# A hybrid decoder layer on eight cores: who adds the last expert rows, and how the program ends

## The edit

Rows 122 to 127 are split now, no longer 120 to 127. VectorE adds rows 113, 115, 117, 119 and 121 whole, as they land (`DVE_WHOLE`); TensorE sums the other rows up to 120 whole, then left halves 122, 124 and 126 (`PE_FIRST`) and right half 122 (`PE_SECOND`). VectorE adds left halves 123, 125, 127 and right halves 123 to 127. Each bank of y has its own semaphore (`half_summed`): VectorE adds the left sum after its left halves, and the right sum after right half 126. The first split of the turned h stands after right half 125. ScalarE makes diagonals for TensorE's rows alone (`PE_ROWS`). The gates of the last head and coefs(14) move in between the dots of the last head. `STAY_WARM` is 5. The first part of the output is stored from ScalarE's queue. The closing Block is opened with `no_gpsimd_drain=True`.

```diff
--- before.py
+++ after.py
@@ -1094,8 +1094,13 @@
     GATE_LO_AFTER = (3, GROUP + 3)
 
 
-    SPLIT = range(SEL - GROUP, SEL)
-    WHOLE = range(SPLIT.start)
+    SPLIT = range(SEL - 6, SEL)
+    DVE_WHOLE = range(SEL - 2 * GROUP + 1, SPLIT.start, 2)
+    PE_WHOLE = [j for j in range(SPLIT.start) if j not in DVE_WHOLE]
+    PE_FIRST, PE_SECOND = SPLIT[::2], SPLIT[:1]
+    DVE_FIRST = [j for j in SPLIT if j not in PE_FIRST]
+    DVE_SECOND = [j for j in SPLIT if j not in PE_SECOND]
+    PE_ROWS = [*PE_WHOLE, *PE_FIRST]
     ident, eps = const["ident"], const["eps"]
     square, ssq, mean, root, rstd, act_t = (norms[n] for n in ("square", "ssq", "mean", "root", "rstd", "act_t"))
     squared, rooted, rstd_ready, wide_ready, projected, h_ready, h_step = (
@@ -1175,8 +1180,8 @@
     s_out = [b[:, 0:KEYS] for b in s_bank]
 
     CHOOSE_PARTS, SCORES_FROM = 19, 8
-    SUMS_AT = len(SPLIT) - 2
-    STAY_WARM = 8
+    SPLIT_LO_AT, SECOND_SUM_AT = DVE_SECOND[2], DVE_SECOND[3]
+    STAY_WARM = 5
     GATE_COLS = [slice(0, 3 * P), slice(3 * P, 6 * P), slice(6 * P, D)]
     OUT_COLS = [GATE_COLS[0], slice(GATE_COLS[0].stop, D)]
     gained = mixed[:, OUT_COLS[0]]
@@ -1208,6 +1213,7 @@
     coef_ready = tl.sem("coef_ready")
     diag_ready = tl.sem("diag_ready")
     summed = tl.sem("summed")
+    half_summed = tl.sems("half_summed", 2)
     sig_ready = tl.sem("sig_ready")
     part_ready = tl.sem("part_ready")
     xn_ready = tl.sem("xn_ready")
@@ -1238,9 +1244,8 @@
         for c in range(PEER_HEADS):
             if c not in projected_first:
                 load_query(c)
-        for n in range(2):
-            sp.wait_ge(scaled_ready[n], 1)
-            sp.dma_start(out_dram[:, OUT_COLS[n]], scaled[:, OUT_COLS[n]]).then_inc(stored, 16)
+        sp.wait_ge(scaled_ready[1], 1)
+        sp.dma_start(out_dram[:, OUT_COLS[1]], scaled[:, OUT_COLS[1]]).then_inc(stored, 16)
         sp.wait_ge(stored, 32)
 
     def gpsimd(pool):
@@ -1283,7 +1288,7 @@
             u_row(j)
             for i in range(v_issued(j - 1), v_issued(j)):
                 v_whole(i)
-        for i in range(SEL - LAG, WHOLE.stop):
+        for i in range(SEL - LAG, SPLIT.start):
             v_whole(i)
         pool.wait_ge(experts_ready, 2 * PEER_HEADS + 1)
         for n in range(2):
@@ -1344,10 +1349,11 @@
 
         def diagonals(g):
             act.wait_ge(coef_ready, g + 1)
-            for j in range(g * GROUP, (g + 1) * GROUP):
-                if j >= DIAGS:
-                    act.wait_ge(summed, j - DIAGS + 1)
-                act.mul(diag[:, j % DIAGS, :], ident[:], coef[:, j:j + 1]).then_inc(diag_ready, 1)
+            for n, j in enumerate(PE_ROWS):
+                if j // GROUP == g:
+                    if n >= DIAGS:
+                        act.wait_ge(summed, n - DIAGS + 1)
+                    act.mul(diag[:, n % DIAGS, :], ident[:], coef[:, j:j + 1]).then_inc(diag_ready, 1)
 
         def gate_weights_hi(k):
             act.mul(w["gate_hi"][:, k, :], w["gate"][:, k, :], w["row_gains"][:, 2, k:k + 1]).then_inc(gate_hi_ready, 1)
@@ -1361,7 +1367,8 @@
                 act.copy(ple[:], joined(wide[:])).then_inc(ple_ready, 1)
             if i == PEER_HEADS - 1:
                 activate(2 * i + 1)
-                diagonals(2 * i)
+                for g in (2 * i, 2 * i + 1):
+                    diagonals(g)
                 break
             diagonals(2 * i)
             if i == PEER_HEADS - 2:
@@ -1402,6 +1409,8 @@
         act.wait_ge(gained_ready, 1)
         act.wait_ge(rstd_ready, LAST + 1)
         act.mul(scaled[:, OUT_COLS[0]], gained, rstd[:, LAST, 0:1]).then_inc(scaled_ready[0], 1)
+        act.wait_ge(scaled_ready[0], 1)
+        act.dma_start(out_dram[:, OUT_COLS[0]], scaled[:, OUT_COLS[0]]).then_inc(stored, 16)
 
     def vector(dve):
         chain = Chain(dve, step)
@@ -1584,13 +1593,18 @@
                         choose(i + 2, part)
                 if i and k == GROUP - 1:
                     coefs(2 * i - 1)
+                    if i == PEER_HEADS - 1:
+                        gates(i)
+                if i == PEER_HEADS - 1 and k == GROUP + 1:
+                    coefs(2 * i)
                 if i == PEER_HEADS - 1 and k in GATE_LO_AFTER:
                     for g in GATE_SPLIT[GATE_LO_AFTER.index(k)]:
                         gate_weights_lo(g)
             if i + 2 == PEER_HEADS - 1:
                 half_experts()
-            gates(i)
-            coefs(2 * i)
+            if i < PEER_HEADS - 1:
+                gates(i)
+                coefs(2 * i)
         coefs(GROUPS - 1)
 
         def split_lo(n):
@@ -1603,33 +1617,34 @@
         h_chain = Chain(dve, h_step)
         h_chain.n = 2
 
-        def add_row(j, n):
-
-            return dve.scalar_tensor_tensor(out=h[:, halves[n]], in0=v_row(j, halves[n]), scalar=coef[:, j:j + 1],
-                                            in1=h[:, halves[n]], op0=ALU.mult, op1=ALU.add)
+        def add_row(j, cols):
+
+            return dve.scalar_tensor_tensor(out=h[:, cols], in0=v_row(j, cols), scalar=coef[:, j:j + 1],
+                                            in1=h[:, cols], op0=ALU.mult, op1=ALU.add)
 
         def add_sum(n):
 
             return dve.tensor_tensor(h[:, halves[n]], h[:, halves[n]], y[:, n, :], ALU.add)
 
-        for n, j in enumerate(SPLIT):
-            if n == SUMS_AT:
-                dve.wait_ge(summed, WHOLE.stop)
-                add_sum(1)
-                h_chain.step(add_sum(0))
+        for j in DVE_WHOLE:
             dve.wait_ge(v_loaded[j % V_RING], 16 * (j // V_RING + 1))
+            h_chain.step(add_row(j, slice(0, D)))
+        for j in DVE_FIRST:
+            dve.wait_ge(v_loaded[j % V_RING], 16 * (j // V_RING + 1))
+            h_chain.step(add_row(j, halves[0]))
+        dve.wait_ge(half_summed[0], 1)
+        add_sum(0).then_inc(h_ready, 1)
+        for j in DVE_SECOND:
+            dve.wait_ge(v_half_loaded[j - SPLIT.start], 16)
             if j < SPLIT[-1]:
-                h_chain.step(add_row(j, 0))
+                h_chain.step(add_row(j, halves[1]))
             else:
-                add_row(j, 0).then_inc(h_ready, 1)
-        for n, j in enumerate(SPLIT):
-            dve.wait_ge(v_half_loaded[n], 16)
-            if j < SPLIT[-1]:
-                h_chain.step(add_row(j, 1))
-            else:
-                add_row(j, 1).then_inc(h_ready, 1)
-            if n == 1:
+                add_row(j, halves[1]).then_inc(h_ready, 1)
+            if j == SPLIT_LO_AT:
                 split_lo(0)
+            if j == SECOND_SUM_AT:
+                dve.wait_ge(half_summed[1], 1)
+                h_chain.step(add_sum(1))
         split_lo(1)
         whole_norm(PLE_NORM)
 
@@ -1693,13 +1708,24 @@
                               start=(k == 0), stop=(k == PLE // P - 1))
         q.then_inc(ple_out, 1)
 
-        for j in WHOLE:
-            pe.wait_ge(diag_ready, j + 1)
+        def sum_row(i, half, last=False):
+            j = PE_ROWS[i]
+            return pe.matmul(y[:, half, :], diag[:, i % DIAGS, :], v_row(j, halves[half]), start=(i == 0), stop=last)
+
+        for i, j in enumerate(PE_ROWS):
+            pe.wait_ge(diag_ready, i + 1)
             pe.wait_ge(v_loaded[j % V_RING], 16 * (j // V_RING + 1))
-            for n in range(2):
-                q = pe.matmul(y[:, n, :], diag[:, j % DIAGS, :], v_row(j, halves[n]), start=(j == 0),
-                              stop=(j == WHOLE[-1]))
-            q.then_inc(summed, 1)
+            if j in PE_FIRST:
+                q = sum_row(i, 0, j == PE_FIRST[-1])
+            else:
+                for half in range(2):
+                    q = sum_row(i, half)
+                q.then_inc(summed, 1)
+        q.then_inc(half_summed[0], 1)
+        for j in PE_SECOND:
+            pe.wait_ge(v_half_loaded[j - SPLIT.start], 16)
+            q = sum_row(PE_ROWS.index(j), 1, j == PE_SECOND[-1])
+        q.then_inc(half_summed[1], 1)
 
         pe.wait_ge(gate_lo_ready, DC)
         pe.wait_ge(ple_ready, 1)
@@ -1741,7 +1767,7 @@
 
 def in_turn(nc, *phases):
 
-    with nc.Block() as block:
+    with nc.Block(no_gpsimd_drain=True) as block:
         @block.sync
         def _(sp):
             for phase in phases:
```

## The program it belongs to

```python
def peer(xn, ...):                       # per token: 8 heads, 16 experts each
    act = gelu(einsum('cd,chkd->chk', xc, expert_u[ic]))
    coef = gc * act                      # gc: softmax over the 16 best scores
    return einsum('chk,chkd->cd', coef, expert_v[ic])
...
h = h + peer(rmsnorm(h, norm_ffn_g), ...)
gate = sigmoid(rmsnorm(h, norm_ple_g) @ w_ple_gate)
h = h + gate * (p @ w_ple_proj)
return rmsnorm(h, norm_final_g)
```

## Baseline

| | us |
|---|---|
| median of 3 runs (lowest to highest) | 648.15 (647.58 to 648.26) |
| the profiled execution's own time | 650.48 |
| its span on the slowest core, core 5 | 648.7 |
| spans of all cores | 632.7 to 648.7 |
| busy: TensorE, VectorE, ScalarE, GpSimd | 482.3, 355.2, 175.8, 310.9 |
| mean rate of the DMAs over the span | 266 GB/s |

### One profiled run, no edit

How to read it: one execution, slowest core, us unless ns; L and a number is a source line. 1 busy time by engine, 2 the same in 40 slices (tenths; PEclk the granted TensorE clock), 3 DMA queues, 4 the chain that set the end, 5 groups by cost and what they waited for, 6 DMA issues and landing times.

```text
span 648.7 us, 5889 instructions; the slowest of 8 cores (632.7 to 648.7 us)
## 1 busy us (share of the span) xinstructions
PE 482.3 (74%) x1898; PEld 292.1 (45%) x1898; DVE 355.2 (55%) x817; ACT 175.8 (27%) x371; POOL 310.9 (48%) x283
## 2 busy tenths in 40 slices
PE   7999999999996358676755775676756665666973
PEld 5997888788586355222212222222222221222363
DVE  4646478686275943985415483444453433466273
ACT  5656244444221006212101321121120220422214
POOL 0001521000032872888878488868545766668610
PEclk9999999999996777979899699998798999899988
DMA  8979200399976996999999999999999999999820
GB/s 228 313 229 306 61 0 6 123 280 326 319 231 204 277 324 206 300 325 326 323 342 328 316 329 314 330 332 316 329 323 322 334 313 325 330 322 324 305 76 33
DMA packets 49742, 172.73 MB, mean 266 GB/s; under 512 B 6024, under 2 KB 7320, under 8 KB 49712
## 3 DMA queue, kind: packets, MB, share of 16 engines
q0 software_dynamic: 36992, 134.23, 63.9%
q1 hardware_dynamic: 12720, 38.12, 18.9%
HBM read 171.74 MB, written 0.52 MB: 266 GB/s over the span
## 4 chain that ended last, share of the span: by engine, by line
DMA 31%; PE 26%; POOL 16%; issue 6%; another core or an unknown queue 6%; DVE 2%; ACT 1%; POOLq 0%; DVEq 0%
DMA w_query<-in_expert_u,expert 13%; DMA w_out_then_query<-in_expert_v,expert 7%; POOL w_out_then_query L1248 5%; POOL u_rows L1248 4%; DMA scaled<-in_expert_v,expert 4%; POOL w_query L1248 3%; DMA v_spare<-in_expert_v,expert 3%; DMA w_out_then_query<-in_expert_v,expert_half 3%; PE y L1700 3%; PE small L1017 2%; PE wide L1661 2%; PE y L1661 2%; PE wide L108 1%; PE y L110 1%
## 5 line engine op out<-in xcount | busy, mean ns | idle before, releaser
L1700 PE MATMUL y<-w_out_then_query,diag 128*128 128x512 f32 x240 | 119.6, 628 | 62.0 <-DMA w_out_then_query<-in_expert_v,expert 41.7
L1579 DVE SCALAR_TENSOR_TENSOR product<-w_query,xn 128x1024 bf16<-128x1024 f32 x80 | 97.5, 1221 | 98.8 <-DMA w_query<-in_expert_u,expert 89.6
L1248 POOL DMA_INDIRECT w_query<-in_expert_u,expert x80 | 84.7, 1058 | 66.8 <-DVE product L1579 37.9
L1350 ACT ACTIVATE diag<-ident,coef 128x128 f32<-128x128 f32 x120 | 41.1, 393 | 266.7 <-issue 115.2
L1700 PEld LDWEIGHTS y<-w_out_then_query,diag 128*128 128x128 f32 x240 | 43.1, 195 | 138.6 <-issue 126.2
L1248 POOL DMA_INDIRECT u_rows<-in_expert_u,expert x48 | 53.1, 1107 | 90.0 <-DVE expert L1521 77.3
L1248 POOL DMA_INDIRECT w_out_then_query<-in_expert_v,expert x60 | 68.5, 1142 | 36.1 <-issue 13.5
L1579 DVE SCALAR_TENSOR_TENSOR product<-u_rows,xn 128x1024 bf16<-128x1024 f32 x48 | 58.4, 1217 | 34.4 <-issue 19.2
L1700 PE MATMUL y<-v_spare,diag 128*128 128x512 f32 x64 | 37.4, 721 | 21.1 <-issue 10.1
L1700 PE MATMUL y<-w_ple_proj,diag 128*128 128x512 f32 x56 | 30.1, 666 | 13.3 <-issue 7.1
L177 POOL TENSOR_TENSOR piece_raw<-piece_raw,piece_gain 128x1024 f32<-128x1024 f32 x3 | 6.6, 2225 | 61.1 <-DMA piece_raw<-in_w_fox_k 61.1
(11 more groups left out here) (326 smaller groups left out, 1037.3 us busy)
## 6 DMA issues: line engine op xcount, KB each, us to landing
piece_raw<-in_w_q SPq DMA_DIRECT2D x8, 512.0 KB, 11.3
w_out_then_query<-in_w_out SPq DMA_DIRECT2D x1, 4096.0 KB, 16.5
w_query<-in_w_query SPq DMA_DIRECT2D x2, 2048.0 KB, 27.7
w_gate<-in_w_ple_gate SPq DMA_DIRECT2D x1, 4096.0 KB, 17.6
w_out_then_query<-in_w_query SPq DMA_DIRECT2D x8, 512.0 KB, 6.4
mix_x<-in_x SPq DMA_DIRECT2D x7, 512.0 KB, 10.3
piece_raw<-in_w_v SPq DMA_DIRECT2D x8, 388.0 KB, 7.4
mix_xt<-in_x_t SPq DMA_DIRECT2D x6, 512.0 KB, 9.9
```

What stands on the lines that cost most here:

```text
L1248: pool.indirect_dma_start(out=rows, out_offset=None, in_=table, in_offset=bass.IndirectOffsetOnAxis(ap=index, axis=0)).then_inc(arrived, 16)
L1350: act.mul(diag[:, j % DIAGS, :], ident[:], coef[:, j:j + 1]).then_inc(diag_ready, 1)
L1579: dve.scalar_tensor_tensor(out=product[:, j % 2, :], in0=u_slots[u_slot(j)], scalar=1.0, in1=xn[:], op0=ALU.mult, op1=ALU.mult, accum_out= ...
L1700: q = pe.matmul(y[:, n, :], diag[:, j % DIAGS, :], v_row(j, halves[n]), start=(j == 0), stop=(j == WHOLE[-1]))
```

## Expected

The slowest core, core 5, bounds the kernel: its last gathers, two turns of h, products, stores and GpSimd's DRAIN. Gains 0.3 + 1.5 + 0.2 + 2.1 = 4.1 us off 648.15 give 644.1 us, range 642.9 to 646.5.

## Measured

The kernel now needs 0.64% less time.

Run by turns on the same chip, the changed kernel took 645.21 us (median of 37 runs, 641.3 to 673.31) and the kernel before 650.09 (37 runs, 645.35 to 689.99). The ratio is 0.9936, with a 95% interval of 0.9914 to 0.9959: 0.64% faster. It leaves out the executions in which the cores of one die were granted a lower clock than the others, as they took several per cent longer in both kernels. On 648.15 us that is 4.1 us (2.7 to 5.6), against 4.1 predicted. On another chip the same two kernels gave 0.9953 (0.9911 to 0.9995), some 3 us. The profiled execution took 646.38 us, and its span on core 5, again the slowest, is 644.4 us, so 2.0 us lie outside the span (1.8 before).

The account below looks back on a forecast made before the run.

Parts of the forecast that it names:

- First turn: TensorE's turn of the first half of h: at 622.6 instead of 622.86 us, gain 0.3 us.
- Turn to turn: From TensorE's first turn of h to its second: 7.0 us for 8.5 as the clock holds, gain 1.5 us.
- Cover: VectorE's right halves, sum and split before the second turn: done by 629.6; the split ready 2 us before TensorE wants it.
- Gates, coefs, warming products: Last head's gates and coefs(14) amid the dots, 5 warming products instead of 8: cost nothing, next to nothing gained.
- The stores: Two output stores at the end, one from ScalarE's queue: issued at 643.33 instead of 643.5, landing 1.9 us, gain 0.2 us.
- A slow store: Rival, chance 0.06: ScalarE's store on its fresh queue lands over 2.6 us after issue; at 7.9 us, 649.3 us.
- The DRAIN: GpSimd's closing DRAIN at program end goes; the 0.5 us exchange follows SyncE at 646.0: gain 2.1 us, bounds 0 to 2.1.
- The rival: At program end, chance 0.15: the DRAIN's time comes back elsewhere, as the end still waits for GpSimd; only 1.8 us gained, 646.3.
- The sum: All gains on core 5: 0.3 + 1.5 + 0.2 + 2.1 = 4.1 us, giving 644.1 us.

Follow-up runs that it names:

- the kernel with the twenty products: Kernel before, plus 20 TensorE products that nothing reads, between its last row and its wait for the left half of h; ratio 1.0019 (0.9954 to 1.0084).

## Review

### Why the prediction was right, and where it was not

**First turn: right, mis-sized by 0.1 us.** The order of the finishes held. VectorE's left half 127 came 3.84 us ahead of the last landing, where I had 3.9. I had TensorE's extra half end as h is ready, and it did: the turn stands 0.14 us behind VectorE's sum. What I did not count is that VectorE's wait for all of TensorE's sums held up this turn by 1.4 to 5.7 us on 7 of 40 cores with the old share, and on none of 72 with the new.

**Turn to turn: right.** 7.08 us on core 5, where I took core 2's 7.0. The step rested on the clock at 2.4 GHz; the windows show it, and two experiments put its cause where the prediction had it: the old share of rows with all else changed is cut on seven cores, and products that only fill TensorE's idle time undo the cut on the cores where they leave 1.3 us or less. TensorE was busier than the two thirds that I took (7.99 of 10.0 us, then 6.13 of 6.70). On core 5 the share as such adds 0.2 us, the clock 1.4. The price is core 5's, which was cut; three of eight cores were not, so how many of the timed executions paid it isn't known.

**Cover: right.** VectorE's second work ended 2.1 us ahead of the second turn (626.72 against 628.82), and 2.0 us of added work vanished in it.

**Gates, coefs, warming products: right at nothing.**

**The stores: wrong, in sign and size.** The step was "from ScalarE's own queue it would be issued at 643.33. Gain 0.2 us", with a landing of 1.9 us. Measured is a loss of 0.7. The landing was 3.1 us, over the 2.6 that I had named as free. ScalarE's product also started 0.27 us later behind VectorE's than before, which alone costs 0.2 us and nothing on top of the slow queue. A slow store stood among the rivals, at 0.06, priced by a landing of 7.9 us. What failed is the choice of value: I took that of the same store on a queue that had been in use, though the sentence said that this queue had moved nothing. By the rule cited from the Trainium skill, "DMA: Bandwidth & Descriptors", section "Issuing engines are not separate DMA queues", a second engine saves sequencer time; here the trace disagrees where the queue had moved nothing before, as ScalarE's sequencer took 1.59 us for what SyncE's does in 0.35. Nor was the gain there once the issue took 0.35 us: 2.57 us on core 5 against 2.55.

**The DRAIN: right, 2.3 us for 2.1.** It is 0.2 over its bound because I let the exchange start at 646.0 and last 0.5 us, where the end follows the landing (645.84) by 0.48. Part of it was spent on the late store, as the DRAIN put back costs only 1.4 us. That most of the time didn't come back elsewhere has three supports. Nothing in the exchange grew (0.48 us on eight cores, in two kernels). Outside the span lie 2.0 us, against 1.8, and 2.17 with the DRAIN alone taken, so at most some 0.3 us came back there. And by core 5's rows, without these 2.3 us the tail would have gained 1.0 us, 0.15%, (0.3% with the earlier last landing), which the interval of 0.41% to 0.86% leaves out. The last is an argument, as the slowest core isn't the same in every execution; no timing alone resolves 2.3 us. The rival drew on the Trainium skill, "Runtime: NRT & Kernel Launch", section "The ~15µs preamble/postamble breakdown", where a kernel is followed by a barrier for all engines. Whatever such a barrier does here, it did not bring the 2.3 us back whole.

**The sum.** 3.3 us in the tail on core 5 against 4.1 predicted: the missing 0.8 are the 0.9 of the stores. Another 1.0 us, of the last landing, made the span's difference 4.2. The same bytes were moved, and GpSimd's last issue started 5.1 us earlier (613.43 against 618.55), but no experiment moved that alone: whether the change earns it or that execution had it by chance stays open. So the closeness of 4.1 to 4.1 is in part luck.

### What to carry to other kernels

Look at what runs beside the last stores, not at the stores alone: a DRAIN of GpSimd that ends 9.3 us after its last instruction costs what it outlasts them, and either an end to GpSimd's work in good time or a Block without it removes that. Work shared so that TensorE is busy until its next burst was worth seven times what the shared additions saved (1.4 against 0.2 us), so an idle stretch of 2 to 3 us ahead of TensorE's critical products is to be priced as a possible cut (8.5 us for 7.05 here). Compare the marks of all cores, not of one: the slowest core of an execution can be one on which a wait that looked free held everything up (2.8 us behind the last landing, where core 5 stood 2 us ahead). And give the last store a queue that the program has used before: ScalarE's used once cost 0.35 us to issue, unused 1.59.

### What the runs showed of the hardware that was not expected

- The closing DRAIN of GpSimd ends at the later of two points: 9.3 us after the end of its last instruction (24 of 24 cores) and 4.7 us after its last gather has landed (7 of 8 cores where that came later).
- ScalarE's queue, used for nothing else, took 1.5 to 2.1 us to issue a store of 192 KB and 3.0 to 3.6 us to land it, on all cores; used once, 450 us earlier, it took 0.35 and 1.9 to 2.2. The issue ends at nearly the same distance from VectorE's product whether it starts early or late.
- ScalarE's product with rstd starts either 0.06 or 0.33 us after VectorE's, the same on all cores of a kernel: 0.33 in the kernel after and in five of its variants, 0.06 in the kernel before, in the variants of before with its product, in the old share of rows, and with `iota` loaded by ScalarE. The old share had its slow issue of the store too (1.81 to 2.1 us) with 0.06, so the queue isn't the cause. These kernels differ in the instructions around it; the cause stays open.
- Idle time of TensorE ahead of the first turn: 1.29 us or less never went with a cut behind it; 2.34 us and more did on all three such cores of the kernel with the twenty products; 3.11 to 7.76 us did on 27 of 32 cores of the four traces with the old share and no filler (five of eight in the kernel before). Within a kernel, cores with the same idle time differ. Split around the second turn (0.95 and 1.40 us), idle time went with a cut on two cores of eight.
- With the old share, VectorE's sum started 2.6 to 5.5 us after TensorE's last product of a row had ended in the trace, with VectorE waiting, on 4 of 40 cores (core 1 with the DRAIN alone taken: 616.31 and 621.06). The cause is open.
